# FF1 scheduled with a growing lag, W_ff1 read plain and cast on chip, FF2's loads on ScalarE's queue

**Profiler page.** How to read it: one execution, slowest core, us unless ns; L and a number is a source line. 1 busy time by engine, 2 the same in 40 slices (tenths; PEclk the granted TensorE clock), 3 DMA queues, 4 the chain that set the end, 5 groups by cost and what they waited for, 6 DMA issues and landing times.

```text
span 2911.4 us, 57263 instructions; the slowest of 8 cores (2896.2 to 2911.4 us)
## 1 busy us (share of the span) xinstructions
PE 2649.3 (91%) x20549; PEld 1732.0 (59%) x20844; DVE 1336.2 (46%) x2408; ACT 1321.6 (45%) x2561; POOL 958.2 (33%) x669
## 2 busy tenths in 40 slices
PE   4567999999999999999999999799999999999996
PEld 2334777777777777777777777676444444444443
DVE  3555566665655665566655565311222222222223
ACT  2656666666666666666666666222111011111111
POOL 1222333333333333333333333322332233333322
PEclk7778999999999999999999999999999999999998
DMA  9632324233332333243333323745434444444331
GB/s 231 130 87 67 95 81 108 86 95 89 98 99 85 101 86 99 81 110 87 92 89 98 99 81 106 196 106 147 157 131 149 155 159 174 144 145 151 139 130 73
DMA packets 107832, 337.44 MB, mean 116 GB/s; under 512 B 11424, under 2 KB 11424, under 8 KB 97440
## 3 DMA queue, kind: packets, MB, share of 16 engines
q1 hardware_dynamic: 85520, 283.16, 27.8%
q0 software_dynamic: 22032, 50.60, 11.8%
HBM read 250.10 MB, written 134.22 MB: 132 GB/s over the span
## 4 chain that ended last, share of the span: by engine, by line
PE 73%; ACT 10%; issue 8%; DMA 5%; DVE 4%; SPq 1%; POOL 0%; ACTq 0%; DVEq 0%; POOLq 0%
PE psum L834 29%; PE psum L802 19%; PE psum L756 8%; PE psum L665 4%; PE psum L663 4%; PE psum L647 4%; DMA hsc<-arena 3%; DMA arena<-w_out 2%; ACT L668 2%; ACT arena L805 2%; ACT arena L669 1%; PE psum L657 1%; PE psum L722 1%; PE psum L714 1%; PE psum L655 1%
## 5 line engine op out<-in xcount | busy, mean ns | idle before, releaser
L802 PE MATMUL psum<-arena 128*128 128x256 bf16 x8192 | 995.9, 273 | 56.0 <-ACT arena L805 53.1
L834 PE MATMUL psum<-arena 128*128 128x512 bf16 x4010 | 883.7, 379 | 10.4 <-POOL arena L856 2.8
L802 PEld LDWEIGHTS psum<-arena 128*128 128x128 bf16 x8192 | 776.2, 98 | 183.5 <-issue 80.0
L834 PEld LDWEIGHTS psum<-arena 128*128 128x128 bf16 x4096 | 399.3, 98 | 491.3 <-issue 15.5
L807 POOL TENSOR_TENSOR arena<-arena 128x512 bf16<-128x512 f32 x256 | 270.2, 1055 | 888.8 <-ACT arena L805 491.8
L805 ACT ACTIVATE arena<-psum 128x512 f32<-128x512 f32 x512 | 300.9, 593 | 346.7 <-PE psum L802 290.2
L634 ACT ACTIVATE arena<-arena 128x1 f32<-128x1 f32 x320 | 87.7, 290 | 773.4 <-DVE arena L847 717.1
L772 POOL TENSOR_TENSOR arena<-arena 128x1024 f32<-128x1024 f32 x128 | 311.4, 2433 | 158.7 <-ACT arena L769 148.8
L841 DVE SCALAR_TENSOR_TENSOR arena<-psum,arena 128x512 f32<-128x512 f32 x128 | 88.6, 692 | 590.8 <-PE psum L834 557.6
L807 DVE TENSOR_TENSOR arena<-arena 128x512 bf16<-128x512 f32 x256 | 250.2, 977 | 194.7 <-ACT arena L805 111.0
L717 DVE SCALAR_TENSOR_TENSOR arena<-psum,arena 128x512 f32<-128x512 f32 x380 | 256.5, 682 | 176.8 <-PE psum L802 87.7
(11 more groups left out here) (84 smaller groups left out, 2257.0 us busy)
## 6 DMA issues: line engine op xcount, KB each, us to landing
hsc<-arena SPq DMA_DIRECT2D x256, 256.0 KB, 2.3
arena<-hsc SPq DMA_DIRECT2D x64, 1024.0 KB, 5.0
arena<-x SPq DMA_DIRECT2D x64, 512.0 KB, 5.9
x1s<-arena SPq DMA_DIRECT2D x64, 512.0 KB, 3.0
arena<-x1s SPq DMA_DIRECT2D x32, 1024.0 KB, 8.2
out<-arena SPq DMA_DIRECT2D x32, 1024.0 KB, 4.6
arena<-xt POOLq DMA_DIRECT2D x64, 256.0 KB, 6.3
arena<-x1s POOLq DMA_DIRECT2D x64, 256.0 KB, 5.8
```

The source lines that it names most:

```text
L802: R.pe(lambda e, fc=fc, ph=ph, z=z: [e.matmul(ph.ap[:, z * 256:(z + 1) * 256], lhsT=w1q[fc // 4].ap[:, c, (fc % 4) * 128:(fc % 4 + 1) * 12 ...
L834: R.pe(lambda e, s_=s_, q=q: [e.matmul(ps[s_][hf].ap, lhsT=hb[fc // 16].ap[:, fc % 16, s_ * 128:(s_ + 1) * 128], rhs=w2c[fc // 4].ap[:, fc ...
```

**Starting point.**

- time, median of 3 runs: 2913.19 us (2910.8 to 2915.12)
- profiled execution: 2912.95 us, span of its slowest core 2911.4 us
- granted TensorE clock, mean by core: 0.971 to 0.973
- TensorE matmul busy: 2649.3 us (91%)
- VectorE, ScalarE, GpSimd busy: 1336.2, 1321.6, 958.2 us
- HBM: read 250.10 MB, written 134.22 MB

**Task.**

```python
proj = x @ w_in                       # q | k | v | u | v_g, 1792 columns
attn = banded_window_attention(q, k, v, sink)      # |t - s| <= 128, 8 heads, 2 kv heads
sgu  = gelu(u) * (W_s @ LN(gelu(v_g)) + b)         # per chunk of 128 positions, 8 groups
mix  = concat(rms_norm(attn), rms_norm(sgu)) @ w_out
x    = layer_norm(ALPHA * x + mix)
h    = square(relu(x @ w_ff1))                     # FF1, 1024 -> 4096
x    = layer_norm(ALPHA * x + h @ w_ff2)           # FF2, 4096 -> 1024
```

**Change tried.** FF1's distance from the blocks is no longer constant: `lag(i)` is 2 for the pairs 0 to 3 and grows by one every four pairs to 6 from pair 16 on, with FF1 at v = 2i + 5.9 + lag(i). W_ff1 is read in 32 pieces of 512 KB on the sync queue as float32 into three staging tiles (the memory of x1T), and cast by VectorE (21 pieces) and GpSimd (11 pieces). W_out is staged in four tiles instead of three. FF2's loads of h and x1 move from the sync queue to ScalarE's, and the first two pairs of them wait for the last transposes of FF1. The position of attention moves from 0.86 to 0.75.

```diff
@@ -46,7 +46,7 @@
 HOP = 80.0
 TBL = 1283.0
 DMA_FIX = 2000.0
-DMA_RATE = {"sp": 250.0, "pool": 150.0}
+DMA_RATE = {"sp": 250.0, "pool": 150.0, "act": 250.0}
 
 def _d_pe(cols):
     return sum((c / 2.4 + 2.5) if c >= 128 else 31.0 for c in cols)
@@ -133,7 +133,7 @@
 
     def dma(self, queue, fn, reads, writes, semkey, nbytes):
         assert self.dma_keys.setdefault(semkey, queue) == queue
-        issue = 120.0 if queue == "sp" else 900.0
+        issue = {"sp": 120.0, "act": 150.0, "pool": 900.0}[queue]
         return self._new(queue, fn, reads, writes, issue, is_dma=True, sem=semkey, nbytes=nbytes)
 
     def schedule(self):
@@ -340,9 +340,11 @@
 
 def build_nc(T=SEQ, dbg=False, verbose=False):
     NB = T // 128
-    LAG = min(6, NB // 2 - 2) // 2 * 2
-    WPF = 3
+    LAG0, LAG1, GROW = 2, 6, 2
     W2G = 2
+
+    def lag(i):
+        return LAG0 + min(LAG1 - LAG0, i * GROW // 8)
     NI = T // 256
     assert NB % 2 == 0 and NB >= 4
 
@@ -475,7 +477,8 @@
     W1OFF = A.off
     w1q = [A.buf(f"w1q{q}", BF16, [8, 512]) for q in range(8)]
     FIRST_END = A.off
-    w1h = [Buf(w1q[k // 2].ap[:, (k % 2) * 4:(k % 2) * 4 + 4, :], f"w1h{k}") for k in range(16)]
+    w1p = [LT(f"w1p{k}") for k in range(32)]
+    w1st = [Buf(x1T_all[i].rearrange("p a b -> p (a b)").bitcast(F32), f"w1st{i}", extra=[b_.lt for b_ in x1T[i]]) for i in range(NX1)]
     tmpA = Buf(ybuf[2].ap[:, 0:384], "tmpA", extra=[ybuf[2].lt])
     tmpB = Buf(ybuf[2].ap[:, 384:768], "tmpB", extra=[ybuf[2].lt])
 
@@ -548,10 +551,22 @@
         R.dma("pool", lambda e: e.dma_start(out=xt.ap.rearrange("p c t -> p (c t)"), in_=xt_in[b * 128:(b + 1) * 128, :]),
               [], [xt], f"xt{b % NXT}", 524288)
 
-    def load_w1(k, after):
-        q, h = divmod(k, 2)
-        R.dma("pool", lambda e: e.dma_start(out=w1h[k].ap.rearrange("p c n -> p (c n)"), in_=w_ff1[q][:, h * 2048:(h + 1) * 2048]),
-              after, [w1h[k], w1q[q]], f"w1q{k}", 1048576)
+    wp = [0]
+
+    def load_w1():
+
+        k = wp[0]
+        wp[0] += 1
+        q, r = divmod(k, 4)
+        sg = w1st[k % NX1]
+        flat = w1q[q].ap.rearrange("p c n -> p (c n)")
+        sl = slice(r * 1024, (r + 1) * 1024)
+        R.dma("sp", lambda e: e.dma_start(out=sg.ap, in_=w_ff1[q][:, sl]), [], [sg], f"w1st{k % NX1}", 524288)
+        rd, wr = ([sg], [w1p[k], w1q[q]]) if r == 0 else ([sg, w1q[q]], [w1p[k]])
+        if k % 3 == 2:
+            R.pool(lambda e: e.tensor_copy(out=flat[:, sl], in_=sg.ap), rd, wr, 512)
+        else:
+            R.dve(lambda e: e.tensor_copy(out=flat[:, sl], in_=sg.ap), rd, wr, 1024, 2)
 
     x_load(0)
     x_load(1)
@@ -605,7 +620,7 @@
         R.pool(lambda e, i=i: e.iota(qz[i].ap.rearrange("p a b -> p (a b)"), [[0, 1024]], base=0, channel_multiplier=0,
                                      allow_small_or_imprecise_dtypes=True), [], [qz[i]], 512)
 
-    V_FRONT, V_SGU, V_ATT, V_MIX, V_FFX, V_FF = 0.0, 0.41, 0.86, 1.69, 4.43 + LAG, 5.2 + LAG
+    V_FRONT, V_SGU, V_ATT, V_MIX, V_FFX, V_FF = 0.0, 0.41, 0.75, 1.69, 5.2, 5.9
 
 
     small_dma("m_gc", gcol, gcol.ap, mix_g)
@@ -613,7 +628,8 @@
     small_dma("m_lg", LG, LG.ap, gmlp_ln_g.partition_broadcast(128), 262144)
     small_dma("m_lb", LB, LB.ap, gmlp_ln_b.partition_broadcast(128), 262144)
     R.act(lambda e: e.activation(out=esink.ap, in_=esink.ap, func=AF.Exp), [esink], [esink], 8, "el")
-    wsf = ybuf[2]
+    wost = w1st + [ybuf[0]]
+    wsf = ybuf[1]
     R.dma("sp", lambda e: e.dma_start(out=wsf.ap, in_=ws_s), [], [wsf], "m_wsf", 524288)
     R.dve(lambda e: e.tensor_reduce(out=rowsum.ap, in_=wsf.ap.rearrange("p (g s) -> p g s", g=8), axis=mybir.AxisListType.X,
                                     op=ALU.add), [wsf], [rowsum], 1024)
@@ -622,9 +638,9 @@
                                              scalar1=rowsum.ap[:, g:g + 1], scalar2=bsT.ap[:, g:g + 1],
                                              op0=ALU.mult, op1=ALU.add), [LB, rowsum, bsT], [LB], 64)
     for c in range(8):
-        st = ybuf[c % 3]
+        st = wost[c % 4]
         R.dma("sp", lambda e, c=c, st=st: e.dma_start(out=st.ap, in_=w_out[c * 128:(c + 1) * 128, :]),
-              [], [st], f"stage{c % 3}", 524288)
+              [], [st], f"stage{c % 4}", 524288)
         R.dve(lambda e, c=c, st=st: e.tensor_scalar(out=w_out_bf[c].ap, in0=st.ap, scalar1=gcol.ap[:, c:c + 1],
                                                     scalar2=None, op0=ALU.mult), [st, gcol], [w_out_bf[c]], 1024, 2)
     small_dma("m_g1", G1, G1.ap, ln1_g.partition_broadcast(128), 524288)
@@ -774,7 +790,7 @@
 
     def ff1_x(i):
         R.tag = f"ff1_x{i}"
-        R.at(2 * i + V_FFX, 0.3, 6)
+        R.at(2 * i + lag(i) + V_FFX, 0.3, 6)
         for s_ in range(2):
             m = 2 * i + s_
             xbb = x1b[s_]
@@ -789,7 +805,7 @@
 
     def ff1(i):
         R.tag = f"ff1{i}"
-        R.at(2 * i + V_FF, 2.0, 72)
+        R.at(2 * i + lag(i) + V_FF, 2.0, 72)
         xt = x1T_all[i % NX1]
         for g in range(8):
             hs = hst[hn[0] % 2]
@@ -801,7 +817,7 @@
                     fc = 4 * g + 2 * k + z
                     R.pe(lambda e, fc=fc, ph=ph, z=z: [e.matmul(
                         ph.ap[:, z * 256:(z + 1) * 256], lhsT=w1q[fc // 4].ap[:, c, (fc % 4) * 128:(fc % 4 + 1) * 128], rhs=xt[:, c, :],
-                        start=(c == 0), stop=(c == 7)) for c in range(8)], [w1q[g]] + x1T[i % NX1], [ph], [256] * 8)
+                        start=(c == 0), stop=(c == 7)) for c in range(8)], [w1q[g]] + w1p[4 * g:4 * g + 4] + x1T[i % NX1], [ph], [256] * 8)
                 R.act(lambda e, ph=ph, r_=r_: e.activation(out=r_.ap, in_=ph.ap, func=AF.Relu), [ph], [r_], 512)
                 eng = R.dve if k == 0 else R.pool
                 eng(lambda e, hs=hs, r_=r_, k=k: e.tensor_tensor(out=hs.ap[:, k * 512:(k + 1) * 512], in0=r_.ap, in1=r_.ap,
@@ -818,10 +834,10 @@
         R.at(1000.0 + i, 0.1, 3)
         hb, xs = hT[i % NHT], x1r[i % 3]
         for g in range(2):
-            R.dma("sp", lambda e, g=g: e.dma_start(out=hb[g].ap.rearrange("p a b -> p (a b)"),
-                                                   in_=hsc[i, :, g * 4096:(g + 1) * 4096]),
-                  h_lt[i][4 * g:4 * g + 4], [hb[g]], f"hT{i % NHT}_{g}", 1048576)
-        R.dma("sp", lambda e: e.dma_start(out=xs.ap, in_=x1s[i * 256:(i + 1) * 256, :].rearrange("(s p) d -> p s d", p=128)),
+            R.dma("act", lambda e, g=g: e.dma_start(out=hb[g].ap.rearrange("p a b -> p (a b)"),
+                                                    in_=hsc[i, :, g * 4096:(g + 1) * 4096]),
+                  h_lt[i][4 * g:4 * g + 4] + ([xgate[NI - 1]] if i < 2 else []), [hb[g]], f"hT{i % NHT}_{g}", 1048576)
+        R.dma("act", lambda e: e.dma_start(out=xs.ap, in_=x1s[i * 256:(i + 1) * 256, :].rearrange("(s p) d -> p s d", p=128)),
               [x1_lt[2 * i], x1_lt[2 * i + 1]], [xs], f"x1r{i % 3}", 1048576)
 
     def ff2(i):
@@ -859,32 +875,29 @@
               [yo], [], f"out{i % 3}", 1048576)
 
 
-    LX = 3 + LAG
     fn = 0
-    wn = 0
     for b in range(NB + 2):
         if b < NB:
             front(b)
-            for _ in range(WPF):
-                if wn < 16:
-                    load_w1(wn, [gate[b]])
-                    wn += 1
+            if b == 0:
+                for _ in range(32):
+                    load_w1()
             sgu(b)
         if b >= 2:
             mix(b - 2)
         if 1 <= b <= NB:
             attention(b - 1)
-        if b >= LX and (b - LX) % 2 == 0:
-            ff1_x((b - LX) // 2)
-            ff1((b - LX) // 2)
-            fn = (b - LX) // 2 + 1
+        while fn < NI and 2 * fn + 3 + lag(fn) <= b:
+            ff1_x(fn)
+            ff1(fn)
+            fn += 1
     small_dma("m_g2", G2, G2.ap, ln2_g.partition_broadcast(128), 524288)
     small_dma("m_b2", B2, B2.ap, ln2_b.partition_broadcast(128), 524288)
     w2n = 0
     for i in range(fn, NI):
         ff1_x(i)
         ff1(i)
-        R.at(2 * i + V_FFX + 0.31, 0.01, 2)
+        R.at(2 * i + lag(i) + V_FFX + 0.31, 0.01, 2)
         for _ in range(W2G):
             if w2n < 8:
                 load_w2(w2n, [xgate[i]])
```

**Effect.** Change in run time: -2.9%.

The changed kernel takes 2828.33 us, against 2913.19 us before: a ratio of 0.9707, 95% interval 0.969 to 0.9724, or 85 us less. The forecast of 2860 us (2825 to 2895) has the right side and the range holds the time, near its lower end; the gain is 85 us where 53 were forecast.

What follows compares the result with a forecast made beforehand. The prediction took TensorE to bound the kernel once FF1 runs, leaving gains at the start and handover: 15 + 35 + 12 = 62 us, 53 kept, giving 2860 us, with 2825 to 2895 in 8 of 10 cases.

Steps and rivals of the forecast that it cites:

- The start: First blocks, where TensorE is not full: earlier weights give 15 us and FF1 running earlier gives 35 us.
- earlier weights: Start: all of W_out ahead of W_ff1 on one queue, with four staging tiles, brings the first mix 15 us earlier.
- the early FF1: Start: FF1(0) moves from position 11.2 to 7.9, running beside blocks without FF1; hides 43 us, 35 taken.
- the casts and the thinner spread: 32 casts lengthen the first blocks and FF1 covers 36 blocks instead of 32; reason for taking 35 us of 43.
- The steady stretch: Once FF1 runs, TensorE is the bound, busy 563.66 us of 600; thinner FF1 leaves it slightly less full.
- The handover: FF1 to FF2, around 1881 us: TensorE waits 12.49 us behind a store of h; loads on ScalarE's queue return 12 us.
- FF2 was forecast to keep its work: FF2, after the handover: its work stays as it was, with no gain or loss in the sum.
- strongest rival: FF2 load on ScalarE's queue or W_ff1 piece on sync holds back work behind it: 2930 us; slower had chance 0.07.
- The discount: Whole kernel: of 62 us summed, 53 kept, for contention of the plain reads with the blocks' own loads.

**Why the prediction was right, and where its terms were off.**

**The main cause.** FF1's new positions make most of the 85 us: put alone into the kernel before, they gave 70 us (2844.11 us). They do two things. FF1 starts at 168 us instead of 280 and runs beside blocks that otherwise leave TensorE waiting at a granted clock of 0.80: between 200 and 250 us it now works 48.51 us of 50 at full clock (2.4 GHz), where it worked 34.21 us. And the order of the operations in the steady stretch from 400 to 1700 us changes, so that short waits that came back with every pair of blocks shrink: TensorE's waits there sum to 69.8 us in the kernel before and to 38.2 us with FF1's new positions alone. The second effect has a substitute: moving attention alone also brings it, so taking FF1's new positions out of the changed kernel cost only some 20 us (2849.36 us).

**The start: forecast 50 us (15 for earlier weights, 35 for the early FF1), measured 55 us at 300 us and 60 at 400.** (A lead here is the work TensorE has done by a time, counted from its weight loads, less that of the kernel before.) Right in mechanism, and the early FF1 right in size: put alone into the kernel before, FF1's new positions led by 34 us at 300 us; taken out of the changed kernel, they took 44 us of its 55.5 away. The forecast of 35 was 43 us from the trace of the kernel before, less 8 for the casts and the thinner spread. The term for the weights was too large. The first mix came 18 us earlier, where 15 were forecast, but that is not 15 us of time: with W_ff1 read as before, cast in the transfer, and the four staging tiles of W_out kept, the first mix was back at 94.0 us, the lead at 300 us was 12 us less, and the kernel took 2834.46 us, so the plain read and the cast on chip are worth about 6 us of the 85. What the casts alone cost the first blocks (VectorE makes 22 of the 32, GpSimd 10) was not separated.

**The steady stretch: forecast slightly less full, measured 27 us gained between 400 and 1700 us.** This step failed, and it had the wrong sign. I took TensorE for the limit there because it was busy 563.66 us of 600 between 400 and 1000 us, and looked only at how much FF1 each block gets. The shift of attention's position, a part of the change, had no term in the sum at all. But 69.8 us of waits of at most 1.1 us lay between 400 and 1700 us, and they came from the order in which the scheduler puts attention, the gate and FF1. The same order repeats for some 23 pairs, so each short wait is paid over and over. Moving attention's position from 0.86 to 0.75 in the kernel before, and nothing else, cut those waits to 23.8 us and the time to 2854.4 and 2857.34 us. FF1's new positions alone gained 24 us in that stretch with attention still at 0.86, and left 38.2 us of waits. So either shift breaks the pattern, and they do not add: both together, with the new loads, gain 27 us there and leave 37.8 us of waits, less of a gain than attention's shift alone (45). That the waits go with the order is shown; why the scheduler's estimate chooses the one order or the other is not.

**A rival for the steady stretch is excluded.** VectorE's squares of FF1 became shorter with the change (mean 977 ns before, 745 after, over the whole run), so less contention on VectorE could look like the cause. But with attention's shift alone they took 1069 ns between 400 and 1700 us, longer than the 1030 ns of the kernel before, while TensorE gained most.

**The handover: forecast 12 us back, measured nothing that can be told from zero.** With FF2's loads put back on the sync queue, the changed kernel took 2823.3 us, not 12 us more; the lead at 1900 us was 85.9 us with the sync queue and 82.9 with ScalarE's. The wait was put down to the order on one queue, and that is the smaller part of it. At the handover one store of h, which lands in 2.3 us in the median, took 23.4 us from issue to landing in the kernel before, 17.6 us with the loads put back on the sync queue, and still 14.1 us with them on ScalarE's. In the changed kernel TensorE still waits, with VectorE behind h's store (start us, us, instruction, idle time and what ended it):

```profile
1769.46 0.69 DVE L823 TENSOR_TENSOR arena<-arena 128x512 bf16<-128x512 f32 x1 [12.14 <-DMA hsc<-arena]
...
1770.30 0.60 ACT L821 ACTIVATE arena<-psum 128x512 f32<-128x512 f32 x1 [8.77 <-DVE arena L823]
...
1771.04 3.36 PE L818 MATMUL psum<-arena 128*128 128x256 bf16 x15 [8.34 <-ACT arena L821]
```

VectorE waits 12.14 us for a staging tile of h to be stored, though no load of FF2 stands on that queue any more. W_ff2 is read in the same stretch (DMA share 0.63 between 1750 and 1800 us); in the changed kernel its first two pieces were issued at 1747 us and the second landed at 1771.4 us, and the slow store ran beside them from 1755.3 to 1769.4 us. Whether W_ff2 is what slows the store is open, since no run moved its reads. The Trainium skill (DMA: Bandwidth & Descriptors, Issuing engines are not separate DMA queues) says that transfers issued by different engines run on the same 16 DMA engines and that spreading them saves only issue time. This case agrees: the loads of h land in 5.6 us from ScalarE's queue, and took 5.0 us from the sync queue before.

**FF2 was forecast to keep its work, and the move of its loads cost a few us.** From 2100 us to the end the lead of the changed kernel falls by 7 us (91.6 to 84.6); with the loads put back on the sync queue it falls by 1 us (95.1 to 94.0). That is the danger that the prediction named as its strongest rival, a load on ScalarE's queue that holds back the work behind it, at a size of 5 us and not of the 70 that it was priced at: ScalarE stands four times, up to 15.2 us, behind a load of x1 that waits for an output to be stored. With the loads on the sync queue it never does. That these waits make the loss is likely and was not tested apart.

**The discount: 9 of the 62 us were kept back for contention of the plain reads.** Contention took nothing from the start as a whole, which gave 60 us for the 50 forecast. The sum of the terms as measured is 60 (up to 400 us) + 27 (up to 1700) - 2 (handover and FF2) = 85 us. That the range held is partly luck: it ends at 2825 us, and the time is 2828.33 us only because the 27 us that were not foreseen were partly paid for by the 12 us of the handover that did not come. With both the forecast handover and the steady gain, the kernel would have come out near 2815 us, outside the range.

**What to carry to other kernels.**

A TensorE that is busy 94% of a repeating stretch is not yet the limit: sum the short waits over the stretch, and try another order of the stages before touching loads or buffers; here one constant was worth 58 us. Where a long stage starts late beside short latency-bound ones, its early start pays for the idle time and for the clock, and both can be read from one stretch. Changes of order do not add up, so test each alone and each taken out, as only the pair shows what is needed and what is enough.

**What was not expected.**

Taking FF1's early start out of the changed kernel cost only some 20 us, though putting it alone into the kernel before gave 70: the other shift gives most of the steady gain without it. One constant, attention's position, was listed last in the change and had no term in the prediction; alone it makes the kernel before 58 us faster, yet putting it back in the changed kernel changes nothing that can be seen (2825.64 and 2831.99 us). And the part of the change that was meant to shorten the handover, FF2's loads on ScalarE's queue, did not pay: without it the kernel took 2823.3 us.
